# Input stage of a two-layer hybrid trunk: a staging tile per block, u transfers on ScalarE's queue, loads in order of use

**Profiler page.** One profiled execution on the slowest core, in us unless ns is written; L12 is line 12 of the kernel. 1 busy time (PEld: TensorE's weight loads), 2 busy tenths in 40 slices (PEclk: granted clock), 3 DMA queues, 4 the chain that ended last, 5 costly groups with the idle time before them and its releaser, 6 DMA issues.

```text
span 2209.0 us, 31091 instructions; the slowest of 8 cores (2190.9 to 2209.0 us)
## 1 busy us (share of the span) xinstructions
PE 2009.4 (91%) x11536; PEld 926.2 (42%) x11536; DVE 1012.9 (46%) x1484; ACT 662.8 (30%) x1096; POOL 85.6 (4%) x160
## 2 busy tenths in 40 slices
PE   2858779999999999999995967999999999999997
PEld 1323344444444444444442424444444444444443
DVE  5547656444453444442261843644445423224226
ACT  3642256222234202323231124632223310110123
POOL 1000000000000000000000000000000000000000
PEclk8978999999999999999998979999999999999999
DMA  8252515222144214334247542431124321322203
GB/s 218 57 96 67 116 34 105 39 39 39 28 136 68 44 24 77 58 67 86 67 120 170 110 86 40 77 77 31 28 39 134 58 39 20 58 39 39 39 10 153
DMA packets 56227, 156.31 MB, mean 71 GB/s; under 512 B 5904, under 2 KB 26768, under 8 KB 52880
## 3 DMA queue, kind: packets, MB, share of 16 engines
q0 software_dynamic: 21456, 77.05, 22.1%
q1 hardware_dynamic: 34624, 77.27, 11.6%
HBM read 191.48 MB, written 27.26 MB: 99 GB/s over the span
## 4 chain that ended last, share of the span: by engine, by line
PE 84%; DVE 6%; ACT 3%; DMA 3%; issue 3%; SPq 1%; DVEq 0%; ACTq 0%
PE ps L253 84%; DMA ud<-stg 2%; DVE tmp L223 1%; SPq L269 1%; DVE h L231 1%; DVE gt L223 1%; ACT po L242 1%; DVE hprev L223 0%; ACT g L242 0%; ACT ps L242 0%; DVE lt L223 0%; DVE cv L223 0%; DVE bp L223 0%; DMA k_mid<-kst 0%; DVE stg L231 0%
## 5 line engine op out<-in xcount | busy, mean ns | idle before, releaser
L253 PE MATMUL ps<-h,slot 128*128 128x512 bf16 x5376 | 1215.9, 382 | 33.4 <-ACT stg L242 15.4
L253 PEld LDWEIGHTS ps<-h,slot 128*128 128x128 bf16 x5376 | 527.3, 99 | 677.6 <-issue 61.5
L223 DVE TENSOR_TENSOR actb<-ps,sgf 128x512 bf16<-128x512 f32 x176 | 121.5, 691 | 420.2 <-PE ps L253 388.6
L253 PE MATMUL ps<-actb,slot 128*128 128x512 bf16 x1408 | 305.8, 379 | 0.0
L242 ACT ACTIVATE sgf<-ps 128x512 f32<-128x512 f32 x176 | 104.9, 596 | 582.6 <-PE ps L253 576.1
L242 ACT ACTIVATE gt<-ps,hb 128x512 f32<-128x512 f32 x192 | 131.5, 687 | 344.7 <-PE ps L253 344.7
L231 DVE SCALAR_TENSOR_TENSOR acc<-gt,ps 128x512 f32<-128x512 f32 x180 | 123.4, 687 | 238.2 <-PE ps L253 235.0
L253 PEld LDWEIGHTS ps<-actb,slot 128*128 128x128 bf16 x1408 | 137.7, 98 | 165.9
L223 DVE TENSOR_TENSOR x<-ps,x 128x512 f32<-128x512 f32 x192 | 130.3, 689 | 133.3 <-PE ps L253 133.2
L260 POOL DMA_DIRECT2D slot<-wts x146 | 77.6, 534 | 1941.9 <-PE ps L253 1902.2
L253 PE MATMUL ps<-mg,slot 128*128 128x512 bf16 x512 | 115.2, 387 | 5.6 <-DVE mg L231 5.6
(11 more groups left out here) (125 smaller groups left out, 1212.7 us busy)
## 6 DMA issues: line engine op xcount, KB each, us to landing
slot<-wts POOLq DMA_DIRECT2D x146, 512.0 KB, 7.0
x<-xT SPq DMA_DIRECT2D x16, 512.0 KB, 19.0
x<-xT SPq DMA_DIRECT2D x4, 2048.0 KB, 18.4
x_mid<-x SPq DMA_DIRECT2D x4, 2048.0 KB, 7.7
x<-x_mid SPq DMA_DIRECT2D x4, 2048.0 KB, 18.9
outT<-x SPq DMA_DIRECT2D x4, 2048.0 KB, 6.8
tab_mid<-ph SPq DMA_DIRECT2D x24, 256.0 KB, 4.1
tab<-tab_mid SPq DMA_DIRECT2D x6, 1024.0 KB, 9.7
```

Of the source, the lines that this page charges most:

```text
L223: return (eng or dve).put(lambda e: e.tensor_tensor(out=out, in0=a, in1=b, op=op), after)
L253: ins = e.matmul(out, lhsT=a, rhs=b, start=start and i == 0, stop=stop and i == n - 1, **kw)
```

**Starting point.**

| before | |
|---|---|
| time, median of 3 runs | 2216.64 us (2214.68 to 2224.21) |
| the profiled execution | 2210.59 us, span 2209.0 us on its slowest core, the eight cores 2190.9 to 2209.0 us |
| TensorE matmuls | busy 2009.4 us, 91% of the span |
| VectorE, ScalarE, GpSimd | busy 46%, 30%, 4% |
| chain that ended last | PE 84%, DVE 6%, ACT 3%, DMA 3%, issue 3% |
| DMA | 156.31 MB, mean 71 GB/s |

**Computes.**

```python
def hybrid_layer(x, ...):                          # x: (2048, 1024) for each core, twice
    h = rms_norm(x, norm1)
    z = h @ w_in                                   # (S, 5120)
    u_a, v_b, u_c = z[..., :512], z[..., 512:1536], z[..., 1536:2048]
    gates = sigmoid(z[..., 2048:] + b_gate)        # 3 x 1024
    y_a = s5_mixer(u_a, ...) @ ssm_w_proj          # diagonal complex recurrence, 32 groups x 64 states
    y_b = conv_module(v_b, ...)                    # GLU, depthwise conv of 31 taps, layer norm, silu, projection
    y_c = pool_mixer(u_c, ...)                     # causal means over 2, 4, 8, 16 minus the input, projection
    x = x + (gates[0] * y_a + gates[1] * y_b + gates[2] * y_c) @ w_out
    h = rms_norm(x, norm2)
    return x + (silu(h @ w_gate) * (h @ w_up)) @ w_down
```

**Modification.**

- Staging: six tiles instead of four. u has a tile for each block in both layers; p has one for each block in layer 0 and a pair of its own in layer 1; the constants' tile KST of layer 0 becomes four.
- Queue: the transfers of u are issued by ScalarE instead of SyncE.
- Loads of layer 1: both tables are asked for before the first u block (before: after its second and third block), W1 in four pieces with a semaphore each, and `st1` of a quarter waits for its own piece.
- Order: in layer 0 all u blocks come before the p blocks, the sums of squares are put into the middle of a u block, and the generator's and the recurrence's steps are dealt out anew. In layer 1 p runs among the first half of c, with the recurrence stepped behind both, and the pool sums move behind the convolutions of blocks 0 and 1.
- Edges: ScalarE copies the banks' first positions into EDGE and so frees the banks; the addition on VectorE then reads the copy.

```diff
-    order = u + p + c if l == 0 else u + c + p
+        order = u + p + c                                             # l == 0
+        order = u + [c[0], p[0], c[1], c[2], p[1], c[3]]              # l == 1
-    STG = [... for i, o in enumerate((0, 4096, 32768, 36864))]
+    STG = [... for i, o in enumerate((0, 4096, 32768, 36864, 8192, 12288))]
-    KSTS = [at("kst0", [4, 2, 128], BF16, o_x + 45056), at("kst", ..., o_rb + 8192)]
+    KSTS = [[at("kst%d" % i, [4, 2, 128], BF16, o_x + 40960 + 2048 * i) for i in range(4)],
+            [at("kst", [4, 2, 128], BF16, o_rb + 8192)] * 4]
...
-            t = dmas(pairs, d_stg[k], toks)
+            t = dmas(act if dst is UD else sp, pairs, d_stg[k], toks)
...
-            k = b % 2                                                 # u_blk
+            k = b
+            after = S["x0_free" if b < 2 else "x2_free"]
-            k = b % 2 + (2 if l else 0)                               # p_blk
+            k = 4 + b % 2 if l else b
+            after = S["x2_free" if k in (2, 3) else "x0_free"]
...
-            e1 = tt(e, ed, UP[:, m], ALU.add, [S["up"], te[-1]])      # pool_sums
+            te.append(actv(e, ed, AF.Identity, [te[-1], S["up"]]))
             for i in bs:
-                bank_free[i] = e1
+                bank_free[i] = te[-1]
+            e1 = tt(e, e, UP[:, m], ALU.add, [S["up"], te[-1]])
...
-                           [bank_free[q4]] + S["ud"] + S["w1"])       # st1
+                           [bank_free[q4]] + S["ud"] + S["w1"][pt])
...
         if l == 0:
-            ... u0, u1, p0, p1, then u2, p2, u3, p3 with the generator's steps
+            ... u0, u1, u2 with squares and norms inside, then:
+            for _ in u_blk(3):
+                step(g0, 2)
+            S["ws_p"] = [slot(l, "p", c) for c in range(2)]
+            for b in range(NB):
                 for _ in p_blk(b):
                     step(g0, 2)
...
         else:
+            begin_ssm()
             drain(u_blk(0))
             lay["last_norm"]()
-            S["w1"] = [dma(sp, W1[:, :], s_w1, d_w1l, lay["rb_free"] + out["w1"])]
+            S["w1"] = [[dma(sp, W1[:, 4 * pt:4 * pt + 4], s_w1[:, 4 * pt:4 * pt + 4], d_w1l[pt], lay["rb_free"] + out["w1"])]
+                       for pt in range(4)]
             for b in range(1, NB):
                 drain(u_blk(b))
-                if b < 3:
-                    load_tab(b - 1)
             sc = ssm()
-            for b in range(NB):
-                for _ in c_blk(b):
-                    step(sc, 3)
-            for b in range(NB):
-                for _ in p_blk(b):
-                    step(sc, 2)
+            cs = (None for b in range(NB) for _ in c_blk(b))
+            pb = (None for b in range(NB) for _ in p_blk(b))
+            for _ in range(8):
+                step(cs)
+                step(sc, 3)
+                for _ in range(2):
+                    step(pb)
+                    step(sc, 1)
+            for _ in cs:
+                step(sc, 3)
+            drain(pb)
             pool_edge()
-            for m in range(4):
-                pool_sums(m)
-                step(sc, 3)
...
         conv(0)
         ln_sum(0)
+        if l:
+            pool_sums(0)
+            pool_sums(1)
         conv(1)
         ln_sum(1)
+        if l:
+            pool_sums(2)
+            pool_sums(3)
```

More of the change, by code:

```diff
@@ L51, in slot_order @@
     c, cd = [("c", m) for m in range(4)], [("cd", i) for i in range(9)]
-    order = u + p + c if l == 0 else u + c + p
+    if l == 0:
+        order = u + p + c
+    else:
+        order = u + [c[0], p[0], c[1], c[2], p[1], c[3]]
     order += cd[:5] + [("glu", 0)] + cd[5:] + [("wpc", 0), ("wpc", 1)]
@@ L144, in build_program @@
     ZERO = at("zero", [96], BF16, o_const + 4960)
-    EDGE = at("edge", [2, 4, 2, 2], F32, o_const + 5152)
     UP = at("up", [4, 4, 2, 2], F32, o_const + 5280)
@@ L178, in build_program @@
     WGS = at("wgs", [4, 128], BF16, o_x + 63488)
-    assert NPT * 64 <= 2048
+    EDGE = at("edge", [4, 4, 2, 2], F32, o_x + 63488 + 1792)
+    assert NPT * 64 <= 1792
     ACC = [at("acc%d" % i, [3, 512], F32, o_rb + 8192 * i) for i in range(2)]
@@ L183, in build_program @@
     ACCE = [at("acce%d" % i, [3, 512], F32, o_rc + 8192 * i) for i in range(2)]
-    STG = [at("stg%d" % i, [4, 512], BF16, o_x + o) for i, o in enumerate((0, 4096, 32768, 36864))]
+    STG = [at("stg%d" % i, [4, 512], BF16, o_x + o) for i, o in enumerate((0, 4096, 32768, 36864, 8192, 12288))]
     SQ = {k: at("sq_" + k, [8, 512], BF16, o) for k, o in (("rb", o_rb), ("s", o_rc))}
@@ L207, in build_program @@
     W1ST = at("w1st", [4, 2, 2, 128], BF16, o_rb + 4096)
-    KSTS = [at("kst0", [4, 2, 128], BF16, o_x + 45056), at("kst", [4, 2, 128], BF16, o_rb + 8192)]
+    KSTS = [[at("kst%d" % i, [4, 2, 128], BF16, o_x + 40960 + 2048 * i) for i in range(4)],
+            [at("kst", [4, 2, 128], BF16, o_rb + 8192)] * 4]
     ps = nc.alloc_psum_tensor("ps", [128, 8, 512], F32)
@@ L262, in dma, with dmas @@
         return tok
-    def dmas(pairs, d, after):
+    def dmas(eng, pairs, d, after):
         d.n += len(pairs)
@@ L268, in dmas @@
         for k, (o, i) in enumerate(pairs):
-            sp.put(lambda e, o=o, i=i: e.dma_start(out=o, in_=i), list(after) + [d.tok] if k == 0 else [],
+            eng.put(lambda e, o=o, i=i: e.dma_start(out=o, in_=i), list(after) + [d.tok] if k == 0 else [],
                    tok if k == len(pairs) - 1 else part)
@@ L382, in gens @@
         zero = [mset(pool, BPS[l][0][:, :], 0.0, begin)] * 2 if l else [mset(pool, BPS[l][i][:, :], 0.0) for i in range(2)]
-        KST, PH = KSTS[l], PHS[l]
+        PH = PHS[l]
         t_dt = actv(dt_, ldt, AF.Exp, [t_cols] + begin)
@@ L475, in inside @@
         def inside(pt):
-            dst = KST[:, :]
+            dst = KSTS[l][pt][:, :]
             kb = lay["x_free"][2] if l == 0 else begin
@@ L500, in inside @@
             out["kpe"] = t
-            k_free[0] = k_free[1] = dma(sp, s_k[:, 4 * pt:4 * pt + 4], KST[:, :], d_k, t_ev)
-            out["k"] = [k_free[0]]
+            out["k"] = [dma(sp, s_k[:, 4 * pt:4 * pt + 4], dst, d_k, t_ev)]
+            if l:
+                k_free[0] = k_free[1] = out["k"][0]
         bp_free, t_bp = [None, None], [None] * 4
@@ L671, in u_blk @@
                 i, t = proj8(w, m % 2, b, [tw])
-                te.append(actv(STG[k][:, m], ps[:, i], AF.Identity, [t] + S["x0_free"] + S["stg_free"][k]))
+                te.append(actv(STG[k][:, m], ps[:, i], AF.Identity, [t] + after + S["stg_free"][k]))
                 bank_free[i] = te[-1]
@@ L688, in p_blk @@
                 i, t = proj8(w, m % 2, b, [tw])
-                te.append(actv(STG[k][:, m], ps[:, i], AF.Identity, [t] + S["x2_free" if l else "x0_free"] + S["stg_free"][k]))
+                te.append(actv(STG[k][:, m], ps[:, i], AF.Identity, [t] + after + S["stg_free"][k]))
                 bank_free[i] = te[-1]
@@ L762, in pool_sums @@
             ed = ps[:, q].rearrange("p b (h c) -> p b h c", h=2)[:, :, :, 0:2]
-            e = EDGE[:, m % 2]
-            e1 = tt(e, ed, UP[:, m], ALU.add, [S["up"], te[-1]])
+            e = EDGE[:, m]
+            te.append(actv(e, ed, AF.Identity, [te[-1], S["up"]]))
             for i in bs:
-                bank_free[i] = e1
+                bank_free[i] = te[-1]
+            e1 = tt(e, e, UP[:, m], ALU.add, [S["up"], te[-1]])
             e1 = tt(e, e, RATIO[:, m], ALU.mult, [e1, t_cols])
@@ L1018, in layer @@
                  acc_free=[None] * 2, mg=[[] for _ in range(4)], var=[None] * 4, rs=[None] * 4, ln=[None] * 4)
-        S["stg_free"] = {k: [] for k in range(4)}
+        S["stg_free"] = {k: [] for k in range(6)}
         S["kst_free"], S["hp_free"] = [], lambda: []
@@ L1057, in layer @@
             finish(0)
-            step(g0, 3)
+            step(g0, 2)
             squares(1)
             S["ws_u"] = [slot(l, "u", c) for c in range(2)]
-            drain(u_blk(0))
+            ub = u_blk(0)
+            step(ub, 2)
             finish(1)
-            step(g0, 6)
+            step(g0, 2)
+            drain(ub)
             squares(2)
-            drain(u_blk(1))
+            ub = u_blk(1)
+            step(ub, 2)
             finish(2)
-            step(g0, 4)
-            S["ws_p"] = [slot(l, "p", c) for c in range(2)]
[L1069 to L1076, removed]
+            step(g0, 1)
+            drain(ub)
+            step(g0, 3)
+            squares(3)
+            ub = u_blk(2)
+            step(ub, 2)
+            finish(3)
+            drain(ub)
+            step(g0, 3)
+            for _ in u_blk(3):
+                step(g0, 2)
+            S["ws_p"] = [slot(l, "p", c) for c in range(2)]
+            for b in range(NB):
                 for _ in p_blk(b):
@@ L1080, in layer @@
             S["tab"][0], S["tab"][1] = out["tab"][0] + out["tab"][1], out["tab"][2] + out["tab"][3]
-            S["w1"] = out["w1"]
+            S["w1"] = [out["w1"]] * 4
             sc = ssm()
```

(51 more changed lines are left out.)

**Predicted.** TensorE was taken to bound the kernel, standing still for transfers where the change acts; 27 us from layer 1, 10 from layer 0 and a little from restarts made 37 us, taken as 35: 2181 us, range 2162 to 2204.

**Outcome.** The kernel now needs 1.1% less time.

The changed kernel took 2191.83 us (median of 4 runs, 2188.91 to 2193.92) against 2215.66 us (2211.04 to 2224.21) before: ratio 0.9887, 95% interval 0.9854 to 0.992 (18 to 32 us), 23.8 us faster.

A forecast was written before the change was run, and what follows sets the result against it.

The forecast's parts named there:

- 27 us from layer 1: Layer 1's input stage: 14 us saved at u, 5 at c's last transfer and about 8 at the pool sums.
- 10 from layer 0: Layer 0's input stage: perhaps 18 us of waits go, about 8 come back, 10 us net.
- a little for the clock: TensorE: matmuls restarting after fewer pauses add a little; no size given.
- Pool sums on two sets of banks: Layer 1: four pool sums wait about 2.6 us each for banks VectorE frees; two sets save about 8 us.
- The convolution's wait for c's last transfer: End of layer 1's input stage: about 6 us of waiting where p's last transfer cost 11.00, so 5 saved.
- The u side: Layer 1 ahead of the recurrence: about 9 us of waiting kept where 15.44 + 7.14 were, so 14 saved.
- the eviction's wait of 15.44 us: Layer 1: TensorE waits for an eviction whose staging tile is still being read; a tile per u block removes it.
- that remaining wait: Layer 1, ahead of the first recurrence matmuls: about 9 us, since u's last transfer and W1 share the crowded DMA.
- the rival in the forecast: ScalarE, evicting every bank, is held issuing u transfers, and layer 0 loses filling work: 2225 us; slower had chance 0.05.
- The second half: Layer 0: u ahead of p gives back about 8 us, as blocks 2 and 3 wait for norms without p.
- The first half: Layer 0: four constants' tiles and free staging take away perhaps 18 of 27.6 us of waits.
- the third wait: Layer 0: the 10.98 us wait, one of three (10.98, 8.74 and 7.84 us) of which perhaps 18 us would go.

**Why it was right, and where its terms were off.**

The forecast was 2181 us (2162 to 2204), faster, as the sum of 27 us from layer 1, 10 from layer 0 and a little for the clock; 2191.83 us were measured, 23.8 us faster. The direction and the place were right, the sum 11 us too large. That the time lies well inside the range is in part luck: of the 27 us of waits that were to go in layer 1, about 13 went (idle time of TensorE in the stage, 43.0 before and 29.7 after, medians of the cores), and nearly 8 us of matmuls that ran faster, counted as "a little", made up for a part.

The main cause of the measured gain is layer 1's input stage: from the first u matmul to the state matmuls it takes 178.7 instead of 199.6 us, 20.9 us (median of the cores), of 21.9 us between the whole traces and 23.8 us between the median times. It has two parts.

- **The order, about 12 us in the trace.** With c, then p, then the pool sums put back as before (and with them p's old staging pair and the old order of the weight loads), and everything else left changed, the stretch from the recurrence's first matmuls to the state matmuls went from 133.3 back to 145.7 us, as before the change (145.1), and the kernel took 2200.2 us. The forecast had two terms here. Pool sums on two sets of banks, hidden behind convolutions, were to save about 8 us: the four waits of 2.6 us, 10.5 us in all, became one of 3.3, so that was right, and it was the order's doing: with the old order they wait 10.5 us whether VectorE or ScalarE reads the edges. The convolution's wait for c's last transfer was to be 6 us where p's had been 11.00: it was 12.53, so this term was -1.5 instead of 5. About 3 of the 12.53 us pass before VectorE, busy with the recurrence, has evicted c's last group (so ScalarE does not evict every bank, as the forecast had it). In the other 9 the transfers run beside three weight loads of 512 KB that are still under way, and land 6 to 7 us after they were asked for, where the four ahead of them took 2.5 to 2.8. That these loads hold c's transfer is read from the trace and was not tried. The two terms make 5.7 us of waiting (core 5); with some small waits that went too, TensorE's idle time fell by 6.8 us (23.9 to 17.2, medians). The other 5.2 are matmuls that took less time (busy 115.7 instead of 120.9 us, medians): the pool sums' 168 matmuls, behind a pause each before, went from 15.6 to 9.3 us, and the convolution's first 288, which now stand behind the longest wait, from 15.8 to 17.7.
- **The u side, 9.2 us instead of 14.** The forecast said that a staging tile for each u block takes the eviction's wait of 15.44 us away and that 9 us of waiting remain at the recurrence. The step that failed is the price of that remaining wait: it was 14.58 us (core 5; median of idle time in the stretch 12.5). So 6.6 of the 9.2 us are waiting (19.1 to 12.5, medians) and 2.6 are matmuls that ran faster. Here the first recurrence matmuls start when the DMA has moved what was asked for ahead of the last u transfer; TensorE can wait early or late for that. With two tiles put back it waited 7.08 and 6.57 us on core 5, in all about as long as the 14.58 us with four (medians 13.5 and 12.5); the tiles' own worth was 3.9 us, mostly matmuls that run slower behind a second pause (busy 35.2 instead of 33.0). Putting the old loads back cost 5.2 us, nearly all of it idle time: the tables' 2 MB, asked for before u, move in a stretch in which the DMA had stood idle. Taking 1.5 MB of W1 out of the way as well made the stretch 5.5 us shorter still. The forecast had the crowded DMA in its sum, and missed that the tables leave it and that the tiles do not shorten the wait. Each part is undone alone here, so their worths (3.9, 5.2 and 1.9 for the queue) overlap and need not add up to 9.2.

The issuing engine decided nothing that could be measured: with u's transfers back on SyncE the kernel took 2185.29 us (2184.42 to 2196.68), a ratio to before of 0.9902 where the changed kernel has 0.9887. The Trainium skill says in "DMA: Bandwidth & Descriptors", section "Issuing engines are not separate DMA queues", that DMAs started by ScalarE, SyncE or GpSimd all run on the same 16 DMA engines, and that issuing from several engines saves only the sequencer's own time. These runs agree as far as they go: ScalarE's queue won 1.9 us in layer 1 and lost 3.6 in layer 0. So the rival in the forecast, ScalarE held by issuing so that the kernel ends slower, did not come true, though ScalarE did spend 8.35 us on the last four issues of layer 1.

**Layer 0, 2.7 us instead of 10.** The forecast took away 18 of 27.6 us of waits by four constants' tiles and gave 8 back, since without p to fill in u waits for the norms. The second half held: waits for the norm grew from 8.6 to 18.6 us, and 9.2 us of waits for the generator's products on VectorE went, which the forecast had not counted. The first half failed: the waits of 8.74 and 7.84 us behind u's transfer and the constants' tile went, but three of together 14.5 us came instead, and the third wait, 10.98 us before, stayed at 11.0 in two pieces. The new dealing of steps puts the generator's last table pieces in front of p's last evictions on ScalarE, which waits there 12.24 and 3.44 us for stores. With these pieces moved behind the p blocks the recurrence's first matmuls ended 17 us sooner, layer 0's state matmuls started 5.7 us sooner and two executions took 2181 and 2186 us. So the waits that went were replaced by the next one in ScalarE's program order.

**The clock, nearly 8 us instead of a little.** The forecast let matmuls that restart after fewer pauses add a little. In layer 1's stage TensorE was busy 2.6 us less ahead of the recurrence's first matmuls and 5.2 us less behind them, with the same instructions: nearly 8 of the 20.9 us. The granted clock rose from 0.85 to 0.91 of full speed in the first stretch and from 0.90 to 0.94 in the second (medians of the cores). The pauses that are left still cost: on core 5 the clock behind the convolution's wait of 12.53 us was 0.51 from 1291.4 to 1296.8 us, the 1.2 GHz level, and 1.00, the 2.4 GHz level, from there to 1304.6 us.

**What to carry to other kernels.**

When a wait ends on a transfer in a stretch where the DMA is full, another buffer may only move the wait, as it did here; look for what was asked for ahead of that transfer and is not needed yet, and ask for it in a stretch where the DMA is idle. Work that waits for buffers of its own should not stand on an engine in front of the evictions that free PSUM banks. Undo each part of a large change alone: here the queue showed no gain, and the edge copies showed none with the old order.

**What was not expected.**

- A second pause of TensorE costs time behind it: 48 matmuls after 7.08 us of waiting took 13.01 us, 0.27 each, while 64 without a pause took 13.98, 0.22 each. The pool sums' matmuls took 0.093 us each with a pause ahead of each group and 0.057 in their new place. The slow clock did not vanish with that but moved on: core 5's granted clock over pool sums and convolution was 0.82 before (1300.8 to 1345 us) and 0.79 after (1278.2 to 1326.2 us), and the convolution's 288 matmuls took 21.46 instead of 15.78 us there.
- Of 17 us by which the recurrence's first matmuls of layer 0 ended sooner once the table pieces were moved, 6 were left at the convolution; the c blocks behind them then waited 2 to 6 us at a time for VectorE.
